# Three 256-column products in place of a 512- and a 256-column one: the stationary-weight projections of a hybrid SSD and sparse-attention layer

## The chip, the cores and the metric

The kernel runs on one core of one Trainium2 chip. The metric is device time in microseconds (us); the kernel before takes 1806.31 us, the median of 3 runs from 1805.87 to 1806.9 us.

## What is computed

One layer of a streaming encoder on 256 frames of 2048 channels, everything in fp32. Cut to the matrix products:

```python
h = rmsnorm(x, norm_mix_pre)                       # (256, 2048)
z, xbc, dt, q, k, v, q_idx, k_idx, w_idx, gates = split(h @ w_in)
y_ssm  = ssd_mixer(z, xbc, dt, ...) @ w_ssm_out    # chunked scan, grouped norm
y_attn = dsa_mixer(q, k, v, q_idx, k_idx, w_idx) @ w_attn_out   # top-64 keys
x = x + rmsnorm((sigmoid(g_a) * y_ssm + sigmoid(g_b) * y_attn) @ w_mix_out, norm_mix_post)
h = rmsnorm(x, norm_ffn_pre)
u = causal_dwconv(h @ w_up)                        # (256, 8192), width 3
x = x + rmsnorm((gelu(u[:, :4096]) * u[:, 4096:]) @ w_down, norm_ffn_post)
```

The weights are read once from memory, about 325 MB through one queue.

## The kernel before

**Split operands.** TensorE works here in fp32r, one pass in which the operands are rounded. To keep fp32 accuracy each operand is split in two: `hi` is the rounded value, `lo` the rest. A product is then three: hi·hi, hi·lo and lo·hi. For the activations `h_s` (later `o_s`, `y_s`) a tile holds hi in columns 0 to 255 (one column per frame, T = 256) and lo in columns 256 to 511. For the weights, a **half** is a piece of 2 x 128 rows by 256 columns: ScalarE writes `w_hi` from the loaded `raw` (`split`, L527), VectorE writes `w_lo` as raw minus hi (`lo`, L914). Both have four buffers, and both engines work three halves ahead of TensorE (`LEAD = 3`).

**Two ways to multiply.** Where the output is wanted with frames on partitions (V, gates, the out projections, down projection), the weights are the moving operand: `wide_part` (L1518), six 512-column matmuls a half, 528 halves. Where it is wanted with channels on partitions (q, k, index, z, xBC, and the up projection), the weights are stationary: `half` (L1507 and L1510), 696 halves. A half gives two output tiles of 128 channels (t = 0, 1) over two blocks of 128 inputs (k = 0, 1). For each tile it issues two matmuls of 512 columns (`w_hi` against hi and lo together, both halves of the bank) and two of 256 columns (`w_lo` against hi, in the upper half of the bank). Eight halves make a pair of tiles in two banks. Every matmul loads its stationary operand first; the profile lists that load as PEld.

**Evacuation.** After the eighth half the sum of the two bank halves is wanted. ScalarE copies the lower half to `tmp` (`main_copy`, L534, which waits for `half_used`, TensorE's count of halves) and VectorE adds the upper half to it (`evac`, L920, which waits for `main_out`), 174 times each. `tile_out` counts the tiles taken out; TensorE waits for it before it starts another pair in the same bank.

**Order and stages.** Every engine's order is written out by hand, one loop per stage: V and Q (projections for attention, index scores), S (eight groups of the SSD branch, with the attention heads between), G (gates, wide), O (out projections, wide), M (mix, wide), U (up projection, 32 turns, stationary), D (down projection, wide). Stationary halves fill Q, S and U.

Of the kernel before, what the change touches and what calls it, by code (L numbers as in the profile page):

```python
# [31 lines left out]
P = 128  # L32
T = 256
# [49 lines left out]
UNCOPIED = V_TILES + 32  # L83
# [40 lines left out]
def build(nc, x, norm_mix_pre, norm_mix_post, norm_ffn_pre, norm_ffn_post, w_in, b_gate, conv_xbc_w,  # L124
# [3 lines left out]
    with ctx:  # L128
# [22 lines left out]
        gate_bias, _ = place("gate_bias", [P, WIDE], F32, at)  # L151
        tmp, at = place("tmp", [P, 2, T], F32, at)
# [94 lines left out]
        main_out, tile_out = sem("main_out"), sem("tile_out")  # L247
# [267 lines left out]
        def _(act):  # L515
# [66 lines left out]
            for p in range(1, 8):  # L582
                for j in range(8):
                    split(0, 0, 8 * p + 8 + j + LEAD)
                    if p == 2 and j == 0:
                        act.wait_ge(small_in, 32)
                        act.activation(small[:, 2:3], small[:, 1:2], ACT.Exp).then_inc(dt_step, 1)
                    if p == 2 and j == 1:
                        act.wait_ge(dt_step, 3)
                        act.activation(dtv[:, 1, :], dtv[:, 0, :], ACT.Abs).then_inc(dt_step, 1)  # L590
                        act.wait_ge(dt_step, 4)
                        act.activation(dtv[:, 2, :], dtv[:, 1, :], ACT.Exp, scale=-1.0).then_inc(dt_step, 1)
                    if p == 2 and j == 3:
                        act.wait_ge(dt_step, 6)
                        act.activation(dtv[:, 4, :], dtv[:, 3, :], ACT.Ln).then_inc(dt_step, 1)
                    if p >= 4 and 1 <= j <= 4:
                        c = 4 * (p - 4) + j - 1
                        act.wait_ge(misc_ready, 1 + c + 1)
                        if c >= 2:
                            act.wait_ge(scored, c - 1)  # L600
                        act.activation(rel[:, c % 2, :], bank[IDX_BANK[c % 4]][:, 0:3 * P], ACT.Relu).then_inc(misc_read, 1)
                    if (p, j) == (7, 7):
                        act.wait_ge(par_mm, 1)
                        act.activation(par[:, KT:4 * P], bank[6][:, KT:4 * P], ACT.Copy)
                        act.activation(par[:, 4 * P:PAR_ROWS], bank[7][:, 0:PAR_ROWS - 4 * P], ACT.Copy)
                        act.activation(par[:, 5 * P:PAR_COLS], bank[7][:, P:P + 32], ACT.Copy).then_inc(par_out, 1)
                for t in range(2):
                    main_copy(0, 0, 0, 8 * p + 15, 2 * p + t, 2 * (p % 2) + t)
            with act.Fori(0, 4) as i:
                for j in range(16):  # L610
                    split(i, 16, 72 + j + LEAD)
                    if j % 8 == 7:
                        for t in range(2):
                            k = j // 8
                            main_copy(i, 16, 4, 72 + j, 16 + 2 * k + t, 2 * k + t)
# [51 lines left out]
            with act.Fori(0, GROUPS) as i:  # L667
                for j in range(40):
# [28 lines left out]
                    if j % 8 == 7:  # L697
                        k = j // 8
                        for t in range(2):
                            main_copy(i, 40, 10, H + j, N + 2 * k + t, (2 * k + t) % 5)  # L700
# [55 lines left out]
            def wide_sq(i, per, h, n, k, use, junk, roots=False):  # L756

                for t in range(2):
# [5 lines left out]
                    act.wait_ge(main_out, i * 4 + (n - UNCOPIED + 2 * k + t))  # L764
                    dst = stat[:, use, q:q + 1] if isinstance(q, int) else stat[:, use, bass.ds(q, 1)]
                    act.activation(junk[:], bank[2 * k + t][:], ACT.Square, accum_out=dst).then_inc(main_out, 1)
# [20 lines left out]
            def mix_turn(i, first):  # L787
                for k in range(2):
                    for j in range(16):
                        split(i, 32, H + 16 * k + j + LEAD)  # L790
                        if first and (k, j) == (0, 1):
                            merged_hi(3)
                    wide_sq(i, 32, H + 16 * k + 15, N, k, 0, mix_junk)
# [46 lines left out]
            def ffn_turn(i, turn):  # L840
                for k in range(2):
# [33 lines left out]
                    for t in range(2):  # L875
                        main_copy(i, 16, 4, H + 8 * k + 7, N + 2 * k + t, 2 * k + t)
# [9 lines left out]
            def down_turn(i, last):  # L886
                for k in range(2):
# [11 lines left out]
                    wide_sq(i, 64, H + 32 * k + 31, N, k, 2, ffn_junk, last and k == 1)  # L899
# [7 lines left out]
        def _(dve):  # L907
# [88 lines left out]
            for p in range(1, 8):  # L996
# [39 lines left out]
                for t in range(2):  # L1036
                    dst = ([k_idx[:], dt_w[:]][t] if p == 1 else q_idx[:, p % 2, t, :] if p < 6 else
                           k_t[:, 2 * (p - 6) + t, :])
                    evac(0, 0, 2 * p + t, 2 * (p % 2) + t, dst)
# [4 lines left out]
            with dve.Fori(0, 4) as i:  # L1044
                links.enter(i, 0, 8)
                for j in range(16):
# [10 lines left out]
                    if j % 8 == 7:  # L1057
                        for t in range(2):
                            k = j // 8
                            evac(i, 4, 16 + 2 * k + t, 2 * k + t, tile_of(q_t, i * 4 + (2 * k + t)))  # L1060
# [101 lines left out]
            with dve.Fori(0, GROUPS) as i:  # L1162
                links.enter(i, 0, 16)
                for j in range(40):
# [35 lines left out]
                    if j % 8 == 7:  # L1200
                        k = j // 8
                        for t in range(2):
                            evac(i, 10, N + 2 * k + t, (2 * k + t) % 5, upad[:, t, 3:3 + T])
# [90 lines left out]
            def wide_gain(i, per, n, b, gain, k, between=None):  # L1294

                for t in range(2):
                    if t and between is not None:
                        between()
                    dve.wait_ge(main_out, i * per + (n - UNCOPIED + t + 1))
# [9 lines left out]
            def total_of_squares(use, n):  # L1309

                dve.wait_ge(main_out, n - UNCOPIED + 8)
# [9 lines left out]
            def mix_turn(i, first):  # L1321
                for k in range(2):
# [6 lines left out]
                    wide_gain(i, 4, N + 2 * k, 2 * k, mix_gain, k, None if first or k == 0 else lambda: total_of_squares(0, N))  # L1329
# [60 lines left out]
            def ffn_turn(i, turn):  # L1390
                for k in range(2):
# [38 lines left out]
                    for t in range(2):  # L1430
                        evac(i, 4, N + 2 * k + t, 2 * k + t, fpad[:, k, t, 2:2 + T], UNCOPIED)
# [11 lines left out]
            def down_turn(i, last):  # L1443
                for k in range(2):
# [10 lines left out]
                    if not last or k == 0:  # L1455
                        wide_gain(i, 4, N + 2 * k, 2 * k, ffn_gain, k)
# [6 lines left out]
            def total_of(t):  # L1463

                dve.wait_ge(main_out, N - UNCOPIED + 7 + t)
# [35 lines left out]
        def _(pe):  # L1501
            def half(i, per, c, src, k0, b0, b1, start):

                pe.wait_ge(lo_done, i * per + (c + 1))
                for t, b in enumerate((b0, b1)):
                    for k in range(2):
                        pe.matmul(bank[b][:], w_hi[:, c % 4, k, P * t:P * t + P], src[:, k0 + k, :],  # L1507
                                  start=start and k == 0, stop=False, skip_group_check=True)
                    for k in range(2):
                        last = pe.matmul(bank[b][:, T:2 * T], w_lo[:, c % 4, k, P * t:P * t + P], src[:, k0 + k, 0:T],  # L1510
                                         start=False, stop=True, skip_group_check=True)
# [62 lines left out]
            for p in range(1, 8):  # L1574
                if p >= 2:
                    pe.wait_ge(tile_out, 2 * p - 2)
                for j in range(8):
                    b = 2 * (p % 2)
                    half(0, 0, 8 * p + 8 + j, h_s, 2 * j, b, b + 1, j == 0)
# [27 lines left out]
            with pe.Fori(0, 4) as i:  # L1607
                for k in range(2):
                    pe.wait_ge(tile_out, i * 4 + (16 + 2 * k - 2))
                    for j in range(8):  # L1610
                        half(i, 16, 72 + 8 * k + j, h_s, 2 * j, 2 * k, 2 * k + 1, j == 0)
# [162 lines left out]
            def up_turn(i, first):  # L1774
                for k in range(2):
                    pe.wait_ge(tile_out, i * 4 + (N + 2 * k - 2))
                    for j in range(8):
                        if first and k == 0:
                            pe.wait_ge(h2_split, 2 * j + 2)
                        half(i, 16, H + 8 * k + j, o_s, 2 * j, 2 * k, 2 * k + 1, j == 0)  # L1780
# [52 lines left out]
```

## Time and profile before

| | us |
|---|---|
| time, median of 3 runs | 1806.31 |
| span of the profiled execution | 1804.8 |
| TensorE matmul (PE) busy | 1785.5 (99%) |
| weight loads (PEld) busy | 1518.9 (84%) |
| VectorE (DVE) busy | 1311.5 (73%) |
| ScalarE (ACT) busy | 1099.8 (61%) |

The profiled execution's own time is its span, 1804.8 us; what lies around the span is taken as the difference to the median, 1.5 us. A matmul's busy time overlaps with that of the next one, because its end is modelled and lies behind the start of its successor: the spacing of starts is read from stretches, not from the mean of one. The chain of waits lists the same instructions end to end, without that overlap.

### The profile page before, as it was taken

Reading aid. Unit: us, or ns where it says so; the run is one execution under the profiler, and the core shown is the slowest. Engines: PE = TensorE matmul, PEld = TensorE weight load, DVE = VectorE, ACT = ScalarE, POOL = GpSimd, SP = SyncE. Lnnn points to the kernel's source line nnn. Section 1 sums busy time; section 2 is a strip of 40 time slices with the busy share of each in tenths; the row PEclk is TensorE's granted clock in tenths of the full one; section 3 lists DMA queues with packets and bytes.
Section 4 is the critical chain, followed back from the end, with each engine's and each line's share of the span. In section 5 each row is a group of like instructions: output and inputs, shape, how many; then the busy total and the mean of one; then the engine's idle time right before and its main releaser. Section 6 shows DMA issues by size and latency. Waiting matters only on the chain.

```text
span 1804.8 us, 34203 instructions
## 1 busy us (share of the span) xinstructions
PE 1785.5 (99%) x9487; PEld 1518.9 (84%) x9487; DVE 1311.5 (73%) x2444; ACT 1099.8 (61%) x2154; POOL 167.6 (9%) x233
## 2 busy tenths in 40 slices
PE   7999999999999999999999999999999999999998
PEld 6888888888888888888888888888888888888886
DVE  6766688888888788788856555555887888875555
ACT  5555566667666666667755455455766666666443
POOL 2000001110110110111100000001111111110000
PEclk9999999999999999999999999999999999999999
DMA  7756665665666665666666666876566666666664
GB/s 222 213 167 188 182 183 174 205 189 173 197 188 193 178 200 162 197 198 199 203 203 188 195 189 188 222 229 200 163 189 190 190 188 189 189 187 191 194 194 160
DMA packets 360519, 345.05 MB, mean 191 GB/s; under 512 B 29121, under 2 KB 287313, under 8 KB 359825
## 3 DMA queue, kind: packets, MB, share of 16 engines
q1 hardware_dynamic: 355120, 325.14, 60.6%
q0 software_dynamic: 5312, 19.23, 3.4%
q8 instruction: 28, 0.46, 0.1%
q14 instruction: 27, 0.21, 0.0%
q10 hardware_dynamic: 32, 0.01, 0.0%
HBM read 342.13 MB, written 2.16 MB: 191 GB/s over the span
## 4 chain that ended last, share of the span: by engine, by line
PE 98%; DVE 1%; ACT 1%; DMA 0%; issue 0%; SPq 0%; DVEq 0%; ACTq 0%
PE bank L1518 39%; PE bank L1507 36%; PE bank L1510 18%; PE bank L1541 3%; PE bank L1650 0%; DMA x_rows<-in_x 0%; PE bank L1628 0%; DVE out_t L1483 0%; PE bank L1555 0%; DVE w_lo L914 0%; PE bank L1713 0%; ACT w_hi L527 0%; PE bank L1757 0%; DVE fcc L1371 0%; ACT L833 0%
## 5 line engine op out<-in xcount | busy, mean ns | idle before, releaser
L914 DVE TENSOR_TENSOR w_lo<-raw,w_hi 128x512 fp32r<-128x512 f32 x1224 | 864.6, 714 | 435.4 <-ACT w_hi L527 424.0
L527 ACT ACTIVATE w_hi<-raw 128x512 fp32r<-128x512 f32 x1224 | 760.1, 628 | 481.3 <-PE bank L1518 272.5
L1507 PE MATMUL bank<-h_s,w_hi 128*128 128x512 f32 x1760 | 559.4, 399 | 0.0
L1510 PEld LDWEIGHTS bank<-h_s,w_lo 128*128 128x128 f32 x1760 | 330.6, 188 | 78.3
L1510 PE MATMUL bank<-h_s,w_lo 128*128 128x256 f32 x1760 | 346.3, 278 | 0.0
L1507 PE MATMUL bank<-o_s,w_hi 128*128 128x512 f32 x1024 | 322.5, 396 | 1.1 <-DVE w_lo L914 0.8
L1518 PE MATMUL bank<-w_hi,y_s 128*128 128x512 f32 x1024 | 316.7, 389 | 0.0
L1507 PEld LDWEIGHTS bank<-h_s,w_hi 128*128 128x128 f32 x1760 | 268.6, 189 | 4.2 <-issue 2.7
L1518 PE MATMUL bank<-w_hi,h_s 128*128 128x512 f32 x832 | 262.0, 391 | 0.3 <-DVE w_lo L914 0.3
L1510 PEld LDWEIGHTS bank<-o_s,w_lo 128*128 128x128 f32 x1024 | 192.4, 188 | 45.5
L1518 PEld LDWEIGHTS bank<-w_hi,y_s 128*128 128x128 f32 x1024 | 192.2, 188 | 39.8
L1510 PE MATMUL bank<-o_s,w_lo 128*128 128x256 f32 x1024 | 201.3, 278 | 0.0
L1518 PE MATMUL bank<-w_lo,y_s 128*128 128x512 f32 x512 | 199.2, 389 | 0.0
L1518 PEld LDWEIGHTS bank<-w_hi,h_s 128*128 128x128 f32 x832 | 156.5, 188 | 33.0 <-DVE w_lo L914 0.7
L1518 PE MATMUL bank<-w_lo,h_s 128*128 128x512 f32 x416 | 162.2, 390 | 0.0
L1507 PEld LDWEIGHTS bank<-o_s,w_hi 128*128 128x128 f32 x1024 | 155.9, 189 | 1.5 <-DVE w_lo L914 1.0
L1518 PEld LDWEIGHTS bank<-w_lo,y_s 128*128 128x128 f32 x512 | 96.1, 188 | 19.9
L534 ACT ACTIVATE tmp<-bank 128x256 f32<-128x256 f32 x174 | 57.3, 381 | 76.7 <-PE bank L1510 76.7
L1518 PEld LDWEIGHTS bank<-w_lo,h_s 128*128 128x128 f32 x416 | 78.3, 188 | 15.3
L511 POOL TENSOR_TENSOR fpad<-fpad,rstd 128x256 f32<-128x256 f32 x64 | 53.0, 850 | 304.9 <-DVE fpad L920 283.5
L1518 PE MATMUL bank<-w_hi,o_s 128*128 128x512 f32 x256 | 79.5, 389 | 0.0
L1103 DVE SCALAR_TENSOR_TENSOR cc<-upad,par,cc 128x256 f32<-128x256 f32 x144 | 59.0, 480 | 0.0
(225 smaller groups left out, 1242.0 us busy)
## 6 DMA issues: line engine op xcount, KB each, us to landing
raw<-in_w_in SPq DMA_DIRECT2D x576, 256.0 KB, 3.0
raw<-in_w_up SPq DMA_DIRECT2D x256, 256.0 KB, 3.2
raw<-in_w_ssm_out SPq DMA_DIRECT2D x128, 256.0 KB, 3.4
raw<-in_w_down SPq DMA_DIRECT2D x128, 256.0 KB, 3.4
raw<-in_w_attn_out SPq DMA_DIRECT2D x64, 256.0 KB, 3.5
raw<-in_w_mix_out SPq DMA_DIRECT2D x64, 256.0 KB, 3.6
cs_rows<-cs_dram POOLq DMA_DIRECT2D x16, 512.0 KB, 5.1
cs_rows<-cs_dram POOLq DMA_DIRECT2D x16, 256.0 KB, 6.3
```

Of the source, the lines that this page charges most:

```text
L511: pool.tensor_tensor(u, u, rstd[:], ALU.mult).then_inc(u_scaled, 1)
L527: act.activation(w_hi[:, c % 4, :, :], raw[:, slot, 2 * m:2 * m + 2, :], ACT.Copy).then_inc(hi_done, 1)
L534: act.activation(tmp[:, n % 2, :], bank[b][:, 0:T], ACT.Copy).then_inc(main_out, 1)
L914: dve.tensor_tensor(w_lo[:, c % 4, :, :], raw[:, (c // 2) % 4, 2 * (c % 2):2 * (c % 2) + 2, :], w_hi[:, c % 4, :, :].bitcast(F32), ALU.sub ...
L1103: ins = dve.scalar_tensor_tensor(out=cc[:, t, :], in0=upad[:, t, n:n + T], scalar=col("xbc_w", tile[t] + n * 48), in1=cc[:, t, :], op0=ALU ...
L1507: pe.matmul(bank[b][:], w_hi[:, c % 4, k, P * t:P * t + P], src[:, k0 + k, :], start=start and k == 0, stop=False, skip_group_check=True)
L1510: last = pe.matmul(bank[b][:, T:2 * T], w_lo[:, c % 4, k, P * t:P * t + P], src[:, k0 + k, 0:T], start=False, stop=True, skip_group_check= ...
L1518: last = pe.matmul(bank[b + t][:], src[:, kt, at + P * t:at + P * t + P], w, start=kt == 0 and w is hi and at == 0, stop=True, skip_group_ ...
L1541: return pe.matmul(o, a, b, start=start, stop=True, skip_group_check=True)
```

## The change

`half` issues, for each tile t and each block k, three matmuls of 256 columns into the same 256 columns of one bank: `w_hi` against hi, `w_hi` against lo, `w_lo` against hi. The two tiles of a pair share one bank. With the sum already in the bank, `evac` becomes a plain copy by VectorE that waits for `half_used` itself; `main_copy`, its buffer `tmp` and the semaphore `main_out` go (what the wide stages counted on it is now counted on `squared`). In the S stage the five pairs use banks 0, 2, 4, 1, 3, and TensorE's wait for `tile_out` there goes back by one tile for k of 2 and more.

```diff
-            def main_copy(i, halves, tiles, h, n, b):
-
-                act.wait_ge(half_used, i * halves + (h + 1))
-                if not isinstance(i, int) or i * tiles + n >= 2:
-                    act.wait_ge(tile_out, i * tiles + (n - 1))
-                act.activation(tmp[:, n % 2, :], bank[b][:, 0:T], ACT.Copy).then_inc(main_out, 1)
...
-            def evac(i, per, n, b, dst, skip=V_TILES):
-
-                dve.wait_ge(main_out, i * per + (n - skip + 1))
-                dve.tensor_tensor(dst, bank[b][:, T:2 * T], tmp[:, n % 2, :], ALU.add).then_inc(tile_out, 1)
+            def evac(i, per, h, b, t, dst):
+
+                dve.wait_ge(half_used, i * per + (h + 1))
+                dve.tensor_copy(dst, bank[b][:, T * t:T * t + T]).then_inc(tile_out, 1)
...
-            def half(i, per, c, src, k0, b0, b1, start):
+            def half(i, per, c, src, k0, b, start):
 
                 pe.wait_ge(lo_done, i * per + (c + 1))
-                for t, b in enumerate((b0, b1)):
+                for t in range(2):
                     for k in range(2):
-                        pe.matmul(bank[b][:], w_hi[:, c % 4, k, P * t:P * t + P], src[:, k0 + k, :],
-                                  start=start and k == 0, stop=False, skip_group_check=True)
-                    for k in range(2):
-                        last = pe.matmul(bank[b][:, T:2 * T], w_lo[:, c % 4, k, P * t:P * t + P], src[:, k0 + k, 0:T],
-                                         start=False, stop=True, skip_group_check=True)
+                        hi = w_hi[:, c % 4, k, P * t:P * t + P]
+                        low = w_lo[:, c % 4, k, P * t:P * t + P]
+                        for w, at in ((hi, 0), (hi, T), (low, 0)):
+                            last = pe.matmul(bank[b][:, T * t:T * t + T], w, src[:, k0 + k, at:at + T],
+                                             start=start and t == 0 and k == 0 and w is hi and at == 0, stop=True,
+                                             skip_group_check=True)
                 last.then_inc(half_used, 1)
...
-                    pe.wait_ge(tile_out, i * 10 + (N + 2 * k - (2 if k < 2 else 3)))
+                    pe.wait_ge(tile_out, i * 10 + (N + 2 * k - (2 if k < 2 else 4)))
...
-                        half(i, 40, H + j, h_s, 2 * m, 2 * k % 5, (2 * k + 1) % 5, m == 0)
+                        half(i, 40, H + j, h_s, 2 * m, 2 * k % 5, m == 0)
```

On TensorE, one half of the S stage, before (two tiles in banks 0 and 1; the suffixes are buffers):

```order
L1507 MATMUL bank0<-h_s_70,w_hi_50 128x512 [waits lo_done]
L1507 MATMUL bank0<-h_s_70,w_hi_50 128x512
L1510 MATMUL bank0<-h_s_70,w_lo_51 128x256 x2
L1507 MATMUL bank1<-h_s_70,w_hi_50 128x512 x2
L1510 MATMUL bank1<-h_s_70,w_lo_51 128x256 x2
```

The same half now, `half` having moved to L1490:

```order
L1490 MATMUL bank0<-h_s_69,w_hi_50 128x256 [waits lo_done]
L1490 MATMUL bank0<-h_s_69,w_hi_50 128x256
L1490 MATMUL bank0<-h_s_69,w_lo_51 128x256
L1490 MATMUL bank0<-h_s_69,w_hi_50 128x256 x2
L1490 MATMUL bank0<-h_s_69,w_lo_51 128x256
L1490 MATMUL bank0<-h_s_69,w_hi_50 128x256 x2
L1490 MATMUL bank0<-h_s_69,w_lo_51 128x256
L1490 MATMUL bank0<-h_s_69,w_hi_50 128x256 x2
L1490 MATMUL bank0<-h_s_69,w_lo_51 128x256
```

Eight matmuls in two banks have become twelve in one; both forms stream 3072 columns.

On VectorE, the end of the first pair of tiles of the S stage (its eighth half), before:

```order
L914 TENSOR_TENSOR w_lo<-raw,w_hi 128x512 [waits hi_done]
L919 ISA
L920 TENSOR_TENSOR upad<-bank,tmp 128x256 [waits main_out]
L919 REGISTER_ALU
L920 TENSOR_TENSOR upad<-bank,tmp 128x256 [waits main_out]
L913 REGISTER_ALU
L914 TENSOR_TENSOR w_lo<-raw,w_hi 128x512 [waits hi_done]
```

The same place now:

```order
L894 TENSOR_TENSOR w_lo<-raw,w_hi 128x512 [waits hi_done]
L900 COPY upad<-bank 128x256 [waits half_used] x2
L893 REGISTER_ALU
L894 TENSOR_TENSOR w_lo<-raw,w_hi 128x512 [waits hi_done]
```

The two tiles leave at the same point of VectorE's order, but the wait is for TensorE itself and not for ScalarE's copy.

## Rows read from the trace of the kernel before

**Rows 1.** The page, busy times, and the granted TensorE clock in 40 slices.

```profile
PE 1785.5 (99%) x9487; PEld 1518.9 (84%) x9487; DVE 1311.5 (73%) x2444; ACT 1099.8 (61%) x2154; POOL 167.6 (9%) x233
...
PEclk9999999999999999999999999999999999999999
```

**Rows 2.** The page, chain of waits: share of the span by engine, by line.

```profile
PE 98%; DVE 1%; ACT 1%; DMA 0%; issue 0%; SPq 0%; DVEq 0%; ACTq 0%
PE bank L1518 39%; PE bank L1507 36%; PE bank L1510 18%; PE bank L1541 3%; PE bank L1650 0%; DMA x_rows<-in_x 0%; PE bank L1628 0%; DVE out_t L1483 0%; PE bank L1555 0%; DVE w_lo L914 0%; PE bank L1713 0%; ACT w_hi L527 0%; PE bank L1757 0%; DVE fcc L1371 0%; ACT L833 0%
```

**Rows 3.** Waits of TensorE: who for whom, us in total, times, longest.

```profile
PE bank L1541 <- DMA x_rows<-in_x: 4.7, 1, 4.7
PE bank L1560 <- DMA mix_rows<-in_norm_mix_pre: 4.1, 1, 4.1
PE bank L1507 <- DVE w_lo L914: 0.8, 1, 0.8
PE bank L1541 <- DVE diag L1346: 0.6, 1, 0.6
```

**Rows 4.** Busy time by stretch: us, PE busy (count), PEld, DVE, ACT, POOL, clock, DMA.

```profile
1310.00:1610.00 300.00, 300.00 (x1725) 261.77 (x1724) 243.60 (x433) 194.77 (x380) 45.47 (x54) 1.00 0.65 189
```

**Rows 5.** Groups of PE in that stretch: count, busy us, mean ns.

```profile
L1507 PE MATMUL bank<-o_s,w_hi 128*128 128x512 f32 x863 | 271.1, 395 | 0.0
L1510 PE MATMUL bank<-o_s,w_lo 128*128 128x256 f32 x862 | 169.3, 278 | 0.0
```

**Rows 6.** Chain in order of time, wide stages: start us, us, what.

```profile
739.58 21.78 PE bank L1518 x96
...
1622.38 171.40 PE bank L1518 x756
```

**Rows 7.** Groups over the span: ends of the tiles, and the two splits.

```profile
L914 DVE TENSOR_TENSOR w_lo<-raw,w_hi 128x512 fp32r<-128x512 f32 x1224 | 864.6, 714 | 435.4 <-ACT w_hi L527 424.0 <-PE bank L1541 0.2
...
L534 ACT ACTIVATE tmp<-bank 128x256 f32<-128x256 f32 x174 | 57.3, 381 | 76.7 <-PE bank L1510 76.7
...
L920 DVE TENSOR_TENSOR upad<-bank,tmp 128x256 f32<-128x256 f32 x80 | 30.2, 419 | 16.7 <-ACT tmp L534 15.3
```

**Rows 8.** Timeline of VectorE at the end of a pair of tiles, U stage.

```profile
1399.98 0.76 DVE L920 TENSOR_TENSOR fpad<-bank,tmp 128x256 f32<-128x256 f32 x2 [0.20 <-ACT tmp L534]
1400.78 1.94 DVE L914 TENSOR_TENSOR w_lo<-raw,w_hi 128x512 fp32r<-128x512 f32 x2
```

**Rows 9.** Chain in order of time, stationary halves of the U stage.

```profile
1400.15 0.46 PE bank L1507 x2
1400.61 0.23 PE bank L1510 x2
1400.84 0.47 PE bank L1507 x2
1401.31 0.23 PE bank L1510 x2
```

**Rows 10.** Line L1510: durations ns min/median/max, first and last start.

```profile
L1510 PE MATMUL bank<-h_s,w_lo x1760: 274/277/287, 39.1 to 727.6; 128*128 128x256 f32 x196
```

**Rows 11.** Timeline of PE: small fp32 matmuls, alike and mixed; L1507 pairs.

```profile
1256.32 1.84 PE L1541 MATMUL bank<-ident,x_again 128*128 128x128 f32 x15
...
345.63 1.47 PE L1541 MATMUL bank<-k_st,q_st 128*128 128x128 f32 x8
346.75 0.81 PE L1507 MATMUL bank<-h_s,w_hi 128*128 128x512 f32 x2
...
1400.68 0.63 PE L1507 MATMUL bank<-o_s,w_hi 128*128 128x512 f32 x2
```

**Rows 12.** Line L1541: durations ns min/median/max of those matmuls.

```profile
L1541 PE MATMUL bank<-k_st,q_st x64: 270/327/382, 217.4 to 667.4; 128*128 128x128 f32 x32, 128*128 128x256 f32 x32
...
L1541 PE MATMUL bank<-ident,x_again x16: 270/275/275, 1256.2 to 1257.9; 128*128 128x128 f32 x16
```

More of the change, by code:

```diff
@@ L82 @@
 V_HALVES, V_TILES = 16, 2
-UNCOPIED = V_TILES + 32
+M_SQ, D_SQ = 0, 8
 IDX_BANK = (5, 6, 7, 4)
@@ L246, in build @@
         hi_done, lo_done, half_used = sem("hi_done"), sem("lo_done"), sem("half_used")
-        main_out, tile_out = sem("main_out"), sem("tile_out")
+        squared, tile_out = sem("squared"), sem("tile_out")
         misc_ready, misc_read = sem("misc_ready"), sem("misc_read")
@@ L606, in _ @@
                         act.activation(par[:, 5 * P:PAR_COLS], bank[7][:, P:P + 32], ACT.Copy).then_inc(par_out, 1)
-                for t in range(2):
-                    main_copy(0, 0, 0, 8 * p + 15, 2 * p + t, 2 * (p % 2) + t)
             with act.Fori(0, 4) as i:
@@ L611, in _ @@
                     split(i, 16, 72 + j + LEAD)
[L612 to L615, printed above, removed]
             H, N = HALF["S"], TILE["S"]
@@ L696, in _ @@
                         z_tanh(i, 3)
[L697 to L700, printed above, removed]
                 z_tanh(i, 4)
@@ L763, in wide_sq @@
                         act.wait_ge(half_used, i * per + (h + 1))
-                    act.wait_ge(main_out, i * 4 + (n - UNCOPIED + 2 * k + t))
+                    if not isinstance(q, int) or n + q:
+                        act.wait_ge(squared, i * 4 + (n + 2 * k + t))
                     dst = stat[:, use, q:q + 1] if isinstance(q, int) else stat[:, use, bass.ds(q, 1)]
-                    act.activation(junk[:], bank[2 * k + t][:], ACT.Square, accum_out=dst).then_inc(main_out, 1)
+                    act.activation(junk[:], bank[2 * k + t][:], ACT.Square, accum_out=dst).then_inc(squared, 1)
                     if roots:
@@ L792, in mix_turn @@
                             merged_hi(3)
-                    wide_sq(i, 32, H + 16 * k + 15, N, k, 0, mix_junk)
+                    wide_sq(i, 32, H + 16 * k + 15, M_SQ, k, 0, mix_junk)
             mix_turn(0, True)
@@ L874, in ffn_turn @@
                                 ffn_hi(f)
-                    for t in range(2):
-                        main_copy(i, 16, 4, H + 8 * k + 7, N + 2 * k + t, 2 * k + t)
             ffn_turn(0, 0)
@@ L898, in down_turn @@
                                 load_root()
-                    wide_sq(i, 64, H + 32 * k + 31, N, k, 2, ffn_junk, last and k == 1)
+                    wide_sq(i, 64, H + 32 * k + 31, D_SQ, k, 2, ffn_junk, last and k == 1)
             with act.Fori(0, 1) as i:
@@ L1038, in _ @@
                            k_t[:, 2 * (p - 6) + t, :])
-                    evac(0, 0, 2 * p + t, 2 * (p % 2) + t, dst)
+                    evac(0, 0, 8 * p + 15, 2 * (p % 2), t, dst)
             linked()
@@ L1298, in wide_gain @@
                         between()
-                    dve.wait_ge(main_out, i * per + (n - UNCOPIED + t + 1))
+                    dve.wait_ge(squared, i * per + (n + t + 1))
                     at = i * (2 * WIDE) + WIDE * k
@@ L1309, in total_of_squares @@
             def total_of_squares(use, n):
-                dve.wait_ge(main_out, n - UNCOPIED + 8)
+                dve.wait_ge(squared, n + 8)
                 total(use)
@@ L1328, in mix_turn @@
                         dve.wait_ge(gain_in[0], 16)
-                    wide_gain(i, 4, N + 2 * k, 2 * k, mix_gain, k, None if first or k == 0 else lambda: total_of_squares(0, N))
+                    wide_gain(i, 4, M_SQ + 2 * k, 2 * k, mix_gain, k, None if first or k == 0 else lambda: total_of_squares(0, M_SQ))
             mix_turn(0, True)
@@ L1455, in down_turn @@
                     if not last or k == 0:
-                        wide_gain(i, 4, N + 2 * k, 2 * k, ffn_gain, k)
+                        wide_gain(i, 4, D_SQ + 2 * k, 2 * k, ffn_gain, k)
             dve.wait_ge(gain_in[1], 16)
@@ L1578, in _ @@
                     b = 2 * (p % 2)
-                    half(0, 0, 8 * p + 8 + j, h_s, 2 * j, b, b + 1, j == 0)
+                    half(0, 0, 8 * p + 8 + j, h_s, 2 * j, b, j == 0)
                     if (p, j) == (3, 6):
@@ L1610, in _ @@
                     for j in range(8):
-                        half(i, 16, 72 + 8 * k + j, h_s, 2 * j, 2 * k, 2 * k + 1, j == 0)
+                        half(i, 16, 72 + 8 * k + j, h_s, 2 * j, 2 * k, j == 0)
             H, N = HALF["S"], TILE["S"]
@@ L1779, in up_turn @@
                             pe.wait_ge(h2_split, 2 * j + 2)
-                        half(i, 16, H + 8 * k + j, o_s, 2 * j, 2 * k, 2 * k + 1, j == 0)
+                        half(i, 16, H + 8 * k + j, o_s, 2 * j, 2 * k, j == 0)
                         if first and k == 0 and j < 6:
```

11 lines of the change are left out of this document (5 added, 6 removed).

## The prediction

> **What bounds the kernel now.** I read the busy times first, then the chain of waits, then TensorE's own waits, and last the stretches. TensorE is busy 99% of the span at a granted clock that stands at its upper level, 2.4 GHz, in every slice; ScalarE and VectorE have a quarter to two fifths of their time free [rows 1]. Busy time of TensorE alone proves little, since matmuls overlap in the record, but the chain says the same: 98% of what ended last is TensorE, 39% the wide matmuls (L1518), 36% and 18% the two forms of the stationary halves (L1507, L1510) [rows 2]. After the start, TensorE waits for nobody longer than 0.8 us, and for no evacuation at all [rows 3]. So only the pace of its matmuls counts, and the change touches the 54% of the span that the 696 stationary halves take.
>
> That pace, now: the stretch from 1310 to 1610 us holds nothing but stationary halves, 1725 matmuls in 300.00 us [rows 4], so eight of them, a half, take 300.00 / 1725 x 8 = 1.391 us. Its 863 matmuls of 512 and 862 of 256 columns [rows 5] are 662,528 columns, 276.1 us at one column per cycle of 2.4 GHz. What is left, 23.9 us over 1725 matmuls, is 13.9 ns for each. The wide stages give the same sum: 96 matmuls of 512 columns in 21.78 us and 756 in 171.40 us [rows 6] are 226.9 and 226.7 ns each, against 213.3 ns for 512 columns, so 13.4 to 13.6 ns over. Two stages with different mean lengths (384 and 512 columns) pay nearly the same excess per matmul, and not the same per column (3.6 and 2.6 ns per 100).
>
> **The change, part by part.**
>
> ScalarE's 174 copies of 381 ns go [rows 7]: 66 us of an engine that TensorE does not wait for [rows 3]. Worth nothing on the path. What hides it is that `w_hi` is three halves ahead; only if ScalarE were late by more than that would the copies be paid.
>
> VectorE's 174 additions of 419 ns become 174 copies. The trace has no plain copy of this shape from a bank; between zero and the addition's 419 ns nothing shows on the path, and I take the addition's. Its wait moves from ScalarE's copy to TensorE's last matmul of the pair. Behind it in VectorE's order stands the next `lo`, and behind that TensorE three halves later: 3 x 1.39 = 4.2 us of cover. The two evacuations took 0.76 us and the two `lo` behind them 1.94 us [rows 8], together 2.7 us, and one ScalarE copy falls out of the front. Price: 0. Without the cover it would be the lateness times 87 pairs, 87 us for each us.
>
> `tile_out` in the S stage: TensorE may start a pair one tile earlier or later than before; it has never waited for it [rows 3]. Price: 0.
>
> The matmuls are the whole sum. A half has the same 3072 columns, but twelve matmuls instead of eight, and as many loads: loads and matmuls have one count, 9487 [rows 1], so a stationary operand used twice in a row (as the wide form does already) is loaded twice. The count rises by 4 x 696 = 2784. A stream of 256-column fp32r matmuls alone does not occur in this trace. With g the spacing of two of them, the change costs 696 x (12 g - 1391 ns) in all, that is 8.35 us for each ns of g around a break-even of 115.9 ns. I bound g from both sides.
>
> From below: in a half, two matmuls of 256 columns take 0.23 us of the chain and two of 512 take 0.46 or 0.47 [rows 9], so 115 and 232 ns. Taken at its word the short one costs half of the long one, and there is no fixed part. The shortest L1510 lasts 274 ns against a median of 277 [rows 10], so the tightest spacing is some 3 ns under it, 112 ns.
>
> From above: the excess of 13.9 ns stays with every matmul: 106.7 + 13.9 = 120.6 ns. The longest L1510 is 10 ns above its median [rows 10]: 125 ns.
>
> These two readings disagree, because the spacings of starts say 115 and the sums over stretches say 120.6. I follow the sums, for three reasons. First, the same 512-column form is spaced by 227 ns where it stands alone [rows 6] and by 232 beside short ones [rows 9]; the most natural reading is that the short ones start early and the long ones pay for it. Second, starts do run ahead of the work: an L1507 is recorded from 346.75 us, though the eight matmuls before it only end at 345.63 + 1.47 = 347.10 us, and its pair then needs 0.81 us where 0.63 is usual [rows 11]. Third, an analogue: fp32 matmuls (two passes, so 106.7 ns for 128 columns). Eight of mixed size, 128 and 256 columns, have seven spacings in 1.47 - 0.38 = 1.09 us for 2560 cycles, 1.067 us, 3 ns over for each; fifteen of 128 columns alone have fourteen spacings in 1.84 - 0.275 = 1.565 us, 111.8 ns each, 5 ns over [rows 11, 12]. Short ones by themselves did not get cheaper than the mixture; they got dearer.
>
> So g = 120.6 ns, a half 1447 ns, and the sum is 696 x (1447 - 1391) = +38.7 us. On the profiled execution: 1804.8 + 38.7 = 1843.5 us of span, and with the 1.5 us around it 1845.0 us, which is also the median 1806.3 plus the same.
>
> The Trainium skill, page "TensorE: Matmul & The Clock Gate", section "Back-to-back issue gap", gives the gap of a lone matmul as its columns over 2.4 GHz plus 2.5 ns. It has the form that I use, a fixed part for each matmul, and so speaks against the change too; but the wide rows show a fixed part of 13.5 ns. With 2.5 ns for each of the four more matmuls the sum would be an estimated 696 x 10 ns = +7 us, about 1813 us.
>
> **The rivals.**
>
> *The excess goes with the columns (faster).* Then g is the 115 ns of the chain, a half 1380 ns, -7.9 us, 1798.4 us. For it speaks that starts are what the profiler sees; against it, that 227 and 232 ns for one form then need another reason. It decides below 115.9 ns. If a stream of equal matmuls settles at the tightest spacing, 112 ns, it is -33 us, 1773 us. Together 0.31.
>
> *Between the two.* Half of the fixed part is real: g = 117.8 ns, a half 1414 ns, +15.6 us, 1822 us. The skill's 2.5 ns would end nearest to this. 0.14.
>
> *The load becomes the bound.* Each matmul loads 128 columns of weights, and the load now has only 256 columns of the matmul before to hide behind. The rows of 111.8 ns show that a load can be done in that time next to fp32 work; beside an fp32r stream that reads at the full rate it may be slower. At 125 ns a half is 1500 ns, +76 us, 1882 us. 0.07.
>
> *VectorE is late.* It now stands at the head of every pair's end; it would take a delay of over 4.2 us, and rows 8 show 2.7. Each us beyond costs 87 us. 0.02.
>
> *No change of pace*, and thus no change at all, is the point 115.9 ns between the first two; it has no mechanism of its own.
>
> **How the numbers follow.** My case, g from 118.5 to 123 ns, has 0.46, and its own range is 1828 to 1865 us. I predict 1845 us. Some 0.2% of the time, 3.6 us, is what a measurement can tell from no change, or 0.43 ns of g. The range of 1790 to 1862 us leaves out about one in ten on each side: g under 113.9 ns, which is a third of the first rival, and g over 122.6 ns, which is most of the load's case and the top of mine. Faster: 0.29, nearly all of the first rival. Same: 0.07, from 115.5 to 116.3 ns, where the first rival and the middle case meet. Slower: 0.64, the rest.
>
> **What would show it.** A stretch of the up projection with nothing but halves should hold 2488 matmuls in 300 us (120.6 ns each); 2609 would be the first rival. The wide stages must keep 226.9 ns, or something else has happened. The granted clock should stand at its upper level throughout. TensorE should still wait for nobody in the halves: a wait for `lo` (VectorE's line) would show that the evacuation has come too late. ScalarE should lose 66 us of busy time without any effect. The prediction is wrong if the 256-column stream alone runs faster than the mixture, that is, if the short spacing of 115 ns was real.

## The result, and the profile after the change

The changed kernel takes 1834.41 us (median, 1833.93 to 1834.42), the kernel before 1806.16 us beside it on the same chip: 1.0155 of it, with an interval of 1.014 to 1.0169. It is slower by 28 us, 1.6%. The profiled execution grew from 1804.8 to 1831.9 us of span, by 27.1 us.

The page after, in the order of [rows 1, 2]: busy times, the granted clock in 40 slices, and the chain that ended last by engine and line. The half's matmuls stand in L1490 now, the wide ones in L1499.

```profile
PE 1813.7 (99%) x12271; PEld 1673.0 (91%) x12271; DVE 1299.6 (71%) x2444; ACT 1053.7 (58%) x1980; POOL 155.0 (8%) x233
...
PEclk9999999999999999999999999999999999999999
...
PE 98%; DVE 1%; ACT 1%; DMA 0%; issue 0%; SPq 0%; DVEq 0%; ACTq 0%
```

There are 2784 more matmuls, and as many more loads. The clock stands at its upper level, 2.4 GHz, in every slice, as before, and TensorE is still 98% of the chain. ScalarE gave up 46 us of busy time and VectorE 12, without any effect on the end. Nor did a new wait appear. TensorE's waits after, against [rows 3]:

```profile
PE bank L1541 <- DMA mix_rows<-in_norm_mix_pre: 4.6, 1, 4.6
PE bank L1522 <- DMA x_rows<-in_x: 4.1, 1, 4.1
PE bank L1522 <- DVE diag L1326: 0.6, 1, 0.6
PE bank L1490 <- DVE w_lo L894: 0.4, 1, 0.4
```

No evacuation (L900) is in the list, and the one wait for a `lo` became shorter. So the time lies in TensorE's own pace. First the stretch of the up projection that holds nothing but halves, by windows (the columns are those of [rows 4]), and it is full of matmuls as before:

```profile
1330.00:1630.00 300.00, 300.00 (x2503) 300.00 (x2502) 227.69 (x418) 170.36 (x313) 44.54 (x53) 1.00 0.63 183
```

The longest two pieces of the chain of after, in order of time (start us, us, what), are that stage and the down projection behind it:

```profile
1321.36 328.58 PE bank L1490 x2736
1649.94 171.40 PE bank L1499 x756
```

328.58 us for 2736 matmuls are 120.1 ns each. The wide stage is what it was, to the digit: 756 in 171.40 us [rows 6]. The timeline of PE shows single starts:

```profile
1499.78 0.28 PE L1490 MATMUL bank<-o_s,w_hi 128*128 128x256 f32 x1
1499.90 0.28 PE L1490 MATMUL bank<-o_s,w_lo 128*128 128x256 f32 x1
1500.02 0.40 PE L1490 MATMUL bank<-o_s,w_hi 128*128 128x256 f32 x2
1500.26 0.28 PE L1490 MATMUL bank<-o_s,w_lo 128*128 128x256 f32 x1
```

Starts at .78, .90, .02 (two, to .26): 0.12 us apart, whatever the weights. Over all halves 7919 of 8289 spacings of consecutive starts read 120 ns. That is 256 columns at 2.4 GHz, 106.7 ns, and 13.3 ns more. The wide matmul's 226.7 ns is 213.3 and the same 13.3.

By the starts of the first and last matmuls of each stage, the query and key stage lost 5.3 us, the S stage 11.6, the U stage 11.3, and the stages of wide matmuls nothing.

### The profile page after: what moved, and what is told of

It is laid out like the page before. It is cut to its first block, busy times and chain, and to the rows that moved or that the text cites. A ratio compares the mean times of both kernels' runs of the same rounds, so it can differ in the third digit from the quotient of the medians.

```text
span 1831.9 us, 39236 instructions
## 1 busy us (share of the span) xinstructions
PE 1813.7 (99%) x12271; PEld 1673.0 (91%) x12271; DVE 1299.6 (71%) x2444; ACT 1053.7 (58%) x1980; POOL 155.0 (8%) x233
## 4 chain that ended last, share of the span: by engine, by line
PE 98%; DVE 1%; ACT 1%; DMA 0%; issue 0%; SPq 0%; DVEq 0%; ACTq 0%
PE bank L1490 54%; PE bank L1499 39%; PE bank L1522 3%; PE bank L1631 0%; DMA x_rows<-in_x 0%; PE bank L1609 0%; DVE out_t L1463 0%; PE bank L1536 0%; DVE w_lo L894 0%; PE bank L1694 0%; ACT w_hi L526 0%; PE bank L1738 0%; DVE fcc L1351 0%; ACT L815 0%; DVE fa L1362 0%
## 5 line engine op out<-in xcount | busy, mean ns | idle before, releaser
L1490 PE MATMUL bank<-h_s,w_hi 128*128 128x256 f32 x3520 | 641.0, 284 | 0.0
L1490 PEld LDWEIGHTS bank<-h_s,w_hi 128*128 128x128 f32 x3520 | 548.7, 192 | 3.3 <-issue 2.7
L1490 PE MATMUL bank<-h_s,w_lo 128*128 128x256 f32 x1760 | 497.8, 283 | 0.0
L1490 PE MATMUL bank<-o_s,w_hi 128*128 128x256 f32 x2048 | 369.8, 283 | 0.7 <-DVE w_lo L894 0.4
L1490 PEld LDWEIGHTS bank<-h_s,w_lo 128*128 128x128 f32 x1760 | 337.4, 192 | 0.0
L1490 PEld LDWEIGHTS bank<-o_s,w_hi 128*128 128x128 f32 x2048 | 319.4, 192 | 1.1 <-DVE w_lo L894 0.6
L1499 PE MATMUL bank<-w_hi,y_s 128*128 128x512 f32 x1024 | 316.8, 389 | 0.0
L1490 PE MATMUL bank<-o_s,w_lo 128*128 128x256 f32 x1024 | 289.8, 283 | 0.0
L1499 PE MATMUL bank<-w_hi,h_s 128*128 128x512 f32 x832 | 261.9, 391 | 0.1
L1499 PEld LDWEIGHTS bank<-w_hi,y_s 128*128 128x128 f32 x1024 | 192.3, 188 | 39.8
L1499 PE MATMUL bank<-w_lo,y_s 128*128 128x512 f32 x512 | 199.2, 389 | 0.0
L1490 PEld LDWEIGHTS bank<-o_s,w_lo 128*128 128x128 f32 x1024 | 196.5, 192 | 0.0
L1499 PEld LDWEIGHTS bank<-w_hi,h_s 128*128 128x128 f32 x832 | 156.3, 188 | 32.6 <-DVE w_lo L894 0.5
L1499 PE MATMUL bank<-w_lo,h_s 128*128 128x512 f32 x416 | 162.0, 389 | 0.0
L1499 PEld LDWEIGHTS bank<-w_lo,y_s 128*128 128x128 f32 x512 | 96.1, 188 | 19.8
L1499 PEld LDWEIGHTS bank<-w_lo,h_s 128*128 128x128 f32 x416 | 78.3, 188 | 15.3
L1499 PE MATMUL bank<-w_hi,o_s 128*128 128x512 f32 x256 | 79.4, 389 | 0.0
L1499 PEld LDWEIGHTS bank<-w_hi,o_s 128*128 128x128 f32 x256 | 48.1, 188 | 9.9
```

The lines of the kernel that those rows point to most:

```text
L1490: last = pe.matmul(bank[b][:, T * t:T * t + T], w, src[:, k0 + k, at:at + T], start=start and t == 0 and k == 0 and w is hi and at == 0, s ...
L1499: last = pe.matmul(bank[b + t][:], src[:, kt, at + P * t:at + P * t + P], w, start=kt == 0 and w is hi and at == 0, stop=True, skip_group_ ...
```

## The experiments

**Who evacuates.** The first run leaves the matmuls of before alone and gives VectorE the copy as well as the addition; ScalarE's calls of `main_copy` go (one of three shown).

```diff
-                for t in range(2):
-                    main_copy(0, 0, 0, 8 * p + 15, 2 * p + t, 2 * (p % 2) + t)
...
-            def evac(i, per, n, b, dst, skip=V_TILES):
+            def evac(i, per, n, b, dst, halves, h, skip=V_TILES):
+                dve.wait_ge(half_used, i * halves + (h + 1))
+                dve.tensor_copy(tmp[:, n % 2, :], bank[b][:, 0:T]).then_inc(main_out, 1)
                 dve.wait_ge(main_out, i * per + (n - skip + 1))
                 dve.tensor_tensor(dst, bank[b][:, T:2 * T], tmp[:, n % 2, :], ALU.add).then_inc(tile_out, 1)
```

> The kernel before with its TensorE work untouched (eight matmuls of a half, 512 and 256 columns) and only the evacuation changed: ScalarE's main_copy is gone, and VectorE itself copies the bank to the temporary tile and then adds it, two instructions a tile. Theory (a fixed price per matmul, evacuation off the path): TensorE waits for nobody, so 1806.2 us within 0.2% (1803 to 1810), while ScalarE's busy time falls by about 66 us and VectorE's rises by about 30. Rival (the slow-down of the change, 28 us, lies wholly or partly in VectorE's later release of banks): 1815 to 1835 us, with new waits of TensorE for VectorE.

Measured: 1819.49 us, 1.0074 (1.006 to 1.0087). My theory missed this one by 13 us. The waits of TensorE say where:

```profile
PE bank L1497 <- DVE w_lo L902: 8.1, 11, 0.8
PE bank L1531 <- DMA x_rows<-in_x: 4.7, 1, 4.7
PE bank L1550 <- DMA mix_rows<-in_norm_mix_pre: 4.0, 1, 4.0
PE bank L1508 <- DVE w_lo L902: 1.0, 1, 1.0
```

Twelve waits for a `lo`, 9.1 us, stand where there was 0.8. Nearly all of the loss, 11.1 us, came in the S stage, and 0.9 us of it in every one of its eight turns at the same place, between the 30th and the 31st half of 40. VectorE's timeline ahead of it in the first turn, and the wait on TensorE:

```profile
254.47 0.42 DVE L908 COPY tmp<-bank 128x256 f32<-128x256 f32 x1
254.92 0.42 DVE L910 TENSOR_TENSOR upad<-bank,tmp 128x256 f32<-128x256 f32 x1
255.26 0.41 DVE L908 COPY tmp<-bank 128x256 f32<-128x256 f32 x1
255.71 0.42 DVE L910 TENSOR_TENSOR upad<-bank,tmp 128x256 f32<-128x256 f32 x1
...
259.84 2.48 DVE L1093 SCALAR_TENSOR_TENSOR cc<-upad,par,cc 128x256 f32<-128x256 f32 x6
262.23 0.68 DVE L902 TENSOR_TENSOR w_lo<-raw,w_hi 128x512 fp32r<-128x512 f32 x1
...
262.97 0.73 PE L1497 MATMUL bank<-h_s,w_hi 128*128 128x512 f32 x2 [0.79 <-DVE w_lo L902]
```

Four instructions of the evacuation stand where there were two, and behind them is a row of elementwise work (six multiply-adds in a row) ahead of the `lo` that TensorE needs. That `lo` had nothing to spare in the kernel before: it ended 54 ns ahead of the start of its half in each of the eight turns, as against 55 ns here, where TensorE is known to wait. So VectorE has no room there for a second instruction a tile, and the wait of 0.79 us is about what the two more instructions take. (VectorE's busy time rose by 56 us where I had expected 30, ScalarE's fell by 43 and not 66.) The change gives VectorE no second instruction: one copy takes the place of one addition. The other run on evacuation is the changed kernel with ScalarE's copies back.

```diff
+                act.activation(tmp[:, n % 2, :], bank[b][:, T * t:T * t + T], ACT.Copy).then_inc(main_out, 1)
...
-                dve.wait_ge(half_used, i * per + (h + 1))
-                dve.tensor_copy(dst, bank[b][:, T * t:T * t + T]).then_inc(tile_out, 1)
+                dve.wait_ge(main_out, i * per + (n - skip + 1))
+                dve.tensor_copy(dst, tmp[:, n % 2, :]).then_inc(tile_out, 1)
```

> The changed kernel with its twelve matmuls of 256 columns, but ScalarE again copies each tile from the bank to the temporary tile (as before), and VectorE copies it on from there. Theory (all of the slow-down is TensorE's spacing, and who evacuates costs nothing): 1834.4 us within 0.2% (1831 to 1838), TensorE's spacing 120.0 ns, ScalarE's busy time 55 to 66 us higher. Rival (dropping ScalarE's copies did bring or cost something that the matmuls hide): outside of that, above all 1837 to 1845 us if the later copies make TensorE or VectorE wait.

Measured: 1833.57 us, 1.0149 (1.0136 to 1.0163), against 1.0155 without them. The copies are back in the trace, ScalarE is busy 43 us longer (I had expected 55 to 66), and no new wait of TensorE came with them:

```profile
L535 ACT ACTIVATE tmp<-bank 128x256 f32<-128x256 f32 x174 | 57.3, 381 | 81.5 <-PE bank L1512 81.5
```

So, within the 0.2% that runs differ by, who evacuates is worth nothing in the changed kernel, and the 28 us are left to the matmuls. That these cost it is shown apart from any evacuation by the split matmuls of the down projection below.

**What the 13.3 ns hang on.** First the target. The changed kernel, with its two tiles in turn, so that no matmul adds into the region that the one just before it writes:

```diff
-                for t in range(2):
-                    for k in range(2):
...
-                        for w, at in ((hi, 0), (hi, T), (low, 0)):
+                for k in range(2):
+                    for n in range(3):
+                        for t in range(2):
...
```

> The changed kernel with the same twelve matmuls of 256 columns in a half, in another order: the two tiles of the bank take turns from matmul to matmul, so that no matmul adds into the region that the one just before it wrote. Theory (a fixed price per matmul whatever its target): 1834.4 us within 0.2%, spacing 120.0 ns in the steady state. Rival (the 13.3 ns are the wait for the region that the matmul before it is still adding to): spacing near 107 to 115 ns, 696 x 12 x 5 to 13 ns = 42 to 109 us less, 1725 to 1792 us.

Measured: 1833.71 us, 1.0154 (1.0138 to 1.0169); 7914 spacings of 120 ns. The region plays no part. Nor does a change of the stationary tile from one matmul to the next, which this order forces every time.

Then the count. In the kernel before, the 768 wide matmuls of the down projection are cut along the moving columns, so that the columns stay and the count grows. Nothing but these matmuls runs on TensorE there.

```diff
+                cuts = ((0, 256), (256, 512)) if c >= HALF["D"] else ((0, WIDE),)
...
-                    last = pe.matmul(bank[b + t][:], src[:, kt, at + P * t:at + P * t + P], w,
+                    for c0, c1 in cuts:
+                        last = pe.matmul(bank[b + t][:, c0:c1], src[:, kt, at + P * t:at + P * t + P], w[:, c0:c1],
...
```

> The kernel before, with each of the 768 wide matmuls of the down projection cut into two of 256 columns with the same stationary tile; columns streamed stay the same, 768 matmuls more. Theory (13.3 ns for every matmul on top of its columns at 2.4 GHz): a pair takes 2 x 120.0 = 240.0 ns against 226.7, so 768 x 13.3 = 10.2 us more, 1816.4 us (1814 to 1819). Rival (excess goes with the columns): no change, 1806 us. Rival (the load of 128 columns is a floor above 120 ns for matmuls that are not in the stationary form): 1824 us or more.

Measured: 1815.31 us. A window of its down projection (columns as in [rows 4]) has 1169 matmuls in 140 us, about 120 ns each, without any halves around them:

```profile
1640.00:1780.00 140.00, 140.00 (x1169) 140.00 (x1168) 71.08 (x103) 65.47 (x110) 0.00 (x0) 1.00 0.58 183
```

The same with four cuts of 128:

> The same cut, but into four matmuls of 128 columns: 2304 matmuls more. Theory of a pure fixed price: each takes 53.3 + 13.3 = 66.7 ns, four 266.7 against 226.7, 768 x 40.0 = 30.7 us more, 1837 us. Theory with a floor of the weight load beside it (the hidden load of 128 columns takes as long as streaming them several times over, and sets the spacing of short matmuls; the shortest spacings seen so far are 111 to 119 ns): four take 444 to 476 ns, 768 x 217 to 249 = 167 to 191 us more, 1973 to 1997 us. Excess with the columns alone: 1806 us.

Measured: 1975.03 us. The same window of this kernel has hardly more matmuls than with 256 columns, although each has half of the columns; ScalarE, VectorE and the transfers (31% and not 58%) slow down with it:

```profile
1640.00:1780.00 140.00, 140.00 (x1256) 140.00 (x1255) 37.63 (x55) 34.51 (x58) 0.00 (x0) 1.00 0.31 99
```

And with one of 384 and one of 128:

> The kernel before, with each of the 768 wide matmuls of the down projection cut into one of 384 and one of 128 columns. Fixed price alone: 173.3 + 66.7 = 240.0 ns for the pair, as for two of 256 columns, so 1815 to 1816 us. With a floor of 111.7 ns for each short matmul (the spacing measured for four of 128 columns): 173.3 + 111.7 = 285 ns, 768 x 58.3 = 44.8 us more, 1851 us. If the floor holds only for the sum of the loads (2 x 111.7 = 223 ns, below 240): 1815 to 1816 us.

Measured: 1851.27 us, as a floor for each short matmul would have it. The window of this kernel:

```profile
1640.00:1780.00 140.00, 140.00 (x979) 140.00 (x978) 59.23 (x86) 53.68 (x89) 0.00 (x0) 1.00 0.46 152
```

Two further runs repeat the cuts into four and into two with half of the stationary columns, `rows = 64` in place of 128. They leave half of the output rows of these products out, so they are no versions of the kernel:

```diff
+                rows = 64 if c >= HALF["D"] else P
...
-                        last = pe.matmul(bank[b + t][:, c0:c1], src[:, kt, at + P * t:at + P * t + P], w[:, c0:c1],
+                        last = pe.matmul(bank[b + t][0:rows, c0:c1], src[:, kt, at + P * t:at + P * t + rows], w[:, c0:c1],
...
```

> As the cut of the down projection into four matmuls of 128 columns (111.7 ns each, 1975 us), but with only 64 of the 128 stationary columns: half of the output rows of the down projection are left out of these products. Theory (111.7 ns is the time of the load of 128 stationary columns, which cannot be hidden behind a shorter matmul): the load halves, the matmul's own 53.3 + 13.3 = 66.7 ns is the limit, 768 x (266.7 - 226.7) = 30.7 us more than before, 1837 us. Rival (111.7 ns is a least time for any matmul of this type, whatever is loaded): 1975 us as with 128. If the 13.3 ns too belong to the load, the spacing goes below 66.7 ns: 53 to 60 ns, 1796 to 1816 us.

Measured: 1816.0 us, under the 1837 of my theory and at the upper end of the third case. The window of this kernel has almost twice the matmuls that it had with 128 stationary columns:

```profile
1640.00:1780.00 140.00, 140.00 (x2337) 140.00 (x2336) 71.30 (x104) 65.08 (x109) 0.00 (x0) 1.00 0.57 185
```

> The cut of the down projection into two matmuls of 256 columns, with only 64 of the 128 stationary columns (half of the output rows of the down projection are left out of these products). With 128 stationary columns a matmul of 256 took 120.0 ns there, and one of 128 columns with 64 stationary 60.0 ns, which is 6.7 ns over its columns and not 13.3. Theory (the excess belongs to the load, in proportion to the stationary columns: 13.3 ns for 128, 6.7 ns for 64): 113.3 ns, two are 226.7, no change against before, 1806 us. Rival (the 13.3 ns are a price of every matmul, and 60.0 ns had another reason): 120.0 ns, 1816 us.

Measured: 1805.35 us, no slower than before. The window of this kernel, where 128 stationary columns had 1169:

```profile
1640.00:1780.00 140.00, 140.00 (x1238) 140.00 (x1236) 75.12 (x109) 68.88 (x116) 0.00 (x0) 1.00 0.60 194
```

A window counts every record that overlaps it, so the spacings in this table are taken from starts, as means over the stretch:

| moving x stationary columns | spacing, ns | columns at 2.4 GHz | over | run, us | ratio |
|---|---|---|---|---|---|
| 512 x 128 (before) | 226.7 | 213.3 | 13.3 | 1806 | 1 |
| 256 x 128 | 120.0 | 106.7 | 13.3 | 1815.31 | 1.0052 (1.0036 to 1.0067) |
| 128 x 128 | 111.7 | 53.3 | 58.3 | 1975.03 | 1.0936 (1.0919 to 1.0953) |
| 384 and 128 x 128, the pair | 286.7 | 213.3 | 73.3 | 1851.27 | 1.0247 (1.0231 to 1.0263) |
| 128 x 64 | 60.0 | 53.3 | 6.7 | 1816.0 | 1.0053 (1.0038 to 1.0069) |
| 256 x 64 | 113.3 | 106.7 | 6.7 | 1805.35 | 0.9995 (0.9985 to 1.0004) |

Three things follow. At 256 and 512 columns the excess goes with the count: both pay the same 13.3 ns, so the cut in two cost 9.3 us by the medians, near the 10.2 of the expectation. At 128 moving columns a floor of 111.7 ns takes over, as the second theory said. It holds for each short matmul and not for the sum of two: the pair of 384 and 128 takes 286.7 ns, so that beside 173.3 ns for the 384 (its columns and 13.3) 113 ns are left for the 128. That is a difference: single starts split the pair otherwise, 227 ns behind a matmul of 384 and 60 behind one of 128.

The third thing I had not expected of a price per matmul. With half of the stationary columns the excess halves too: 6.7 ns at 256 and at 128 moving columns alike, and the floor of 111.7 ns is gone. Cut in two and narrowed, the down projection is no slower than uncut, although it has twice the matmuls. So the price is not one of the instruction as such. It goes with the number of stationary columns, 128 or 64. Since those runs also halve the rows that a matmul writes, whether it is the load or the output that costs is argued and not shown. For the load speaks that its own records shorten too, from 192 to 134 ns in these stages.

**The order within a half.** If the excess were bound to loads that hide badly behind short matmuls, the order of long and short ones in the half of before might matter, and a better one would beat both kernels. I tried both directions: the four wide ones first, and long and short in turn.

```diff
                 for t, b in enumerate((b0, b1)):
                     for k in range(2):
                         pe.matmul(bank[b][:], w_hi[...], src[:, k0 + k, :], ...)
+                for t, b in enumerate((b0, b1)):
                     for k in range(2):
                         last = pe.matmul(bank[b][:, T:2 * T], w_lo[...], src[:, k0 + k, 0:T], ...)
```

> The kernel before, with the eight matmuls of a half in another order: the four of 512 columns of both tiles first, then the four of 256. Theory (13.3 ns a matmul, and the 6.6 ns by which a mixed half, 1393.3 ns, exceeds 4 x 226.7 + 4 x 120.0 = 1386.7 ns belongs to the changes of width, of which there are now two a half and not four): 3 ns a half, 696 x 3.3 = 2.3 us less, 1803.7 us (1801.4 to 1806.2). Rival (the excess belongs to the half as such, or each change of width upsets several matmuls): 1806 us or up to 5 us more.

```diff
                     for k in range(2):
                         pe.matmul(bank[b][:], w_hi[...], src[:, k0 + k, :], ...)
-                    for k in range(2):
                         last = pe.matmul(bank[b][:, T:2 * T], w_lo[...], src[:, k0 + k, 0:T], ...)
```

> The kernel before, with long and short matmuls of a half in turn (512, 256, 512, 256 for each tile, in place of 512, 512, 256, 256); same matmuls, same regions. Putting all wide ones first cost 10 ns a half (1403.3 ns). Theory (what a mixed half takes beyond 4 x 226.7 + 4 x 120.0 = 1386.7 ns grows with the length of the stretches of one width, since a long matmul hides the load for the short one behind it): 1387 to 1393 ns a half, 696 x 0 to 6.6 ns = 0 to 4.6 us less than before, 1801.5 to 1806 us, and this would beat both kernels. Rival (each change of width costs): eight changes and not four, 1400 ns or more, 1811 us or more.

Measured: 1810.94 us, 1.0024 (1.0014 to 1.0033), and 1812.37 us, 1.0033 (1.002 to 1.0046). Both are slower than the order of before. Half after half in the U stage takes 1393.3 ns before, 1403.3 with the wide ones first, 1413.3 in turn; the same eight matmuls each apart from the others would be 4 x 226.7 + 4 x 120.0 = 1386.7. My theory missed both runs, and although each time landed in the range of its rival, no one account fits the two, since fewer changes of width cost more and more changes cost more too. In the S stage the two orders cost only 1.2 and 0.4 us. What a mixed half pays beyond its matmuls stays open. No complete version that I ran beats the kernel before.

## Why the prediction came out as it did

**What bounds the kernel**: right in the main. TensorE's pace decides, and the clock did not move. But that TensorE waits for nobody in the halves was not exact: the kernel before has short waits for VectorE in the S stage that no list shows, some 2.3 us in all (below).

**The excess stays with every matmul, so g = 120.6 ns**: right in the mechanism, and 0.6 ns too high: 120.0 ns. My first reason, that short starts beside long ones run early and the long ones pay for it, held: alone, the short ones are at 120 and not at the 115 of the chain [rows 9]. The rival of an excess that goes with the columns, and the middle case of 117.8 ns, are refuted by the cut into two of 256, at 120.0 ns without a half around them. The 0.6 ns came from taking the excess of a mixed stream: by starts a matmul of the mixed half pays (1393.3 - 1280) / 8 = 14.2 ns beyond its columns, one in a stream of one width 13.3. My third reason, 111.8 ns for fp32 matmuls of 128 columns, may have been another thing: 128 columns of fp32r, with half of the time to stream, took 111.7 ns in the cut into four. No run separates the two. And the excess does not belong to a matmul as such: every matmul of the halves has 128 stationary columns, and with 64 it was 6.7 ns.

The stretch held 2503 matmuls, where I had written 2488 for my case and 2609 for the rival. The count itself is a little high, for the reason that mis-sized my base.

**The base, 1391 ns a half**: 2 ns too low. The 1725 of [rows 4] count records that began before the window and reach into it. With records of 395 and 278 ns and a spacing of 174 ns those are about two; 300 us / 1723 x 8 is 1393 ns, and the starts give 1393.3.

**The sum, +38.7 us**: the mis-sized term. (As printed, 696 x (1447 - 1391) is 39.0.) With the true g and base it is 696 x (1440.0 - 1393.3) = +32.5 us. Measured were 27.1 us of span and 28.3 of the medians, and the stages say where the rest is. Their halves at 46.7 ns each would be 5.6 us in the query and key stage (120 halves), 14.9 in S (320) and 11.9 in U (256), against 5.3, 11.6 and 11.3. So of the 11.6 us by which the forecast exceeds the span, 6.2 are g and the base, 4.3 the stages, and 1.1 lie outside of the halves: at the start, in the gates, behind the last matmul.

The largest gap, 3.3 us, is in S. I had priced every half as one in a steady stream that waits for nobody. The largest part of it is a wait that no list shows, and the slow start behind it. In the kernel before, the 31st half of every turn starts 54 ns behind the end of its `lo`; no idle time is counted, because the modelled end of the matmul ahead of it lies behind that start. VectorE and TensorE of the kernel before in the second turn (start us, us, what):

```profile
321.87 2.46 DVE L1103 SCALAR_TENSOR_TENSOR cc<-upad,par,cc 128x256 f32<-128x256 f32 x6
324.25 0.69 DVE L914 TENSOR_TENSOR w_lo<-raw,w_hi 128x512 fp32r<-128x512 f32 x1
...
324.99 0.73 PE L1507 MATMUL bank<-h_s,w_hi 128*128 128x512 f32 x2
325.56 0.40 PE L1510 MATMUL bank<-h_s,w_lo 128*128 128x256 f32 x2
...
326.59 0.87 PE L1541 MATMUL bank<-mt,xdt 128*64 128x256 f32 x8
```

The same half of the changed kernel:

```profile
331.64 0.68 DVE L894 TENSOR_TENSOR w_lo<-raw,w_hi 128x512 fp32r<-128x512 f32 x1
...
332.61 0.40 PE L1490 MATMUL bank<-h_s,w_hi 128*128 128x256 f32 x2
332.85 0.28 PE L1490 MATMUL bank<-h_s,w_lo 128*128 128x256 f32 x1
...
334.14 0.87 PE L1522 MATMUL bank<-mt,xdt 128*64 128x256 f32 x8
```

Its slower halves give VectorE time: the `lo` ends 0.29 us ahead of the half, and nothing waits. Before, the first two wide matmuls behind the wait take 325.56 - 324.99 = 0.57 us, where 0.47 is usual; after, the first two take 0.24, the usual pace. The half is 1.60 us before and 1.53 after: here the changed kernel is faster. Over the eight turns the 30th and 31st halves became 0.76 us shorter, where 0.75 longer was the price: 1.5 us.

The second part is a wait of the same kind: behind the 38th half the scan's matmuls that read `mt_b` start 0.13 us after VectorE has written it in every turn before, and 0.9 us after that now. The matmuls up to the next half take 0.1 us less a turn: 0.8 us. The third part: the other six halves a turn that stand right behind other matmuls grew by 27 ns in the mean and not 47: 0.9 us. All this is read from the two traces; no run tests a part alone.

**ScalarE's copies, VectorE's copies and `tile_out`, all at 0**: right within the noise. For ScalarE's copies the run that puts them back shows it; for the other two, that the list of waits after has none for them. (ScalarE's busy time fell by 46 us, and not by the 66 of 174 x 381 ns, since consecutive records overlap.) But the reason for VectorE, 4.2 us of cover against 2.7 of work, was read in the U stage, and does not hold in S, as the run with VectorE's second instruction showed: there the cover of one `lo` was already used up. The price was nothing because VectorE's work at the end of a tile stayed one instruction of the same length (415 ns after, 419 before), not because there was room for more.

**The load becomes the bound**: wrong at this size, and closer than its place among the rivals says. The floor is at 111.7 ns for 128 stationary columns, 8 ns under the 120.0 of the change, and the cut into 128 cost 169 us with it.

**The Trainium skill**, page "TensorE: Matmul & The Clock Gate", section "Back-to-back issue gap": its form, columns over the clock and a fixed part, is what the traces show at 256 and 512 columns. Its 2.5 ns are not: 13.3 ns with 128 stationary columns and 6.7 with 64 were measured for these fp32r matmuls; the prediction's estimate of +7 us from it stood against 28.

## What to carry to other kernels

Where TensorE's pace is the bound, count matmuls and not only columns: splitting 3072 columns into twelve pieces and not eight cost 46.7 ns a half here, more than any tidier evacuation could return, since nobody waited for the evacuation. To price a shape that a trace does not show, divide whole stretches by starts in steady streams of one shape, never the spacing of a short instruction beside a long one. And price an engine's slack in the stage where it is busiest: a second VectorE instruction a tile cost 0.6 us in the U stage and 11 in S. Where records overlap, a list of waits misses the short ones: compare the end of what an instruction needs with its start, and take a small lag that is the same in every turn for a wait.

## What was not expected of the hardware

The fixed part of a matmul halves with the number of stationary columns: 13.3 ns at 128, 6.7 ns at 64, or 32 and 16 cycles of 2.4 GHz. A stream of 128 moving columns by 128 stationary ones runs at 111.7 ns, more than twice its columns, and by 64 stationary ones at 60.0.

The order of long and short matmuls of one half is worth 10 to 20 ns in 1393, with the order 512, 512, 256, 256 the best of the three that ran; why is open.
